# Expert outputs summed into one DRAM row per token by accumulating indirect transfers, in place of a gather at the end

## What was changed

Each row of x1 in DRAM gets eight more columns: its token number plus one, its two expert numbers and its two gates. They are computed in `route` and travel with the row. For each expert VectorE reads these columns of the loaded rows, picks the gate that belongs to this expert and the token number (a spare row number where the slot is empty), and multiplies the product by that gate as it takes it out of PSUM. GpSimd then adds each half of 96 rows to a DRAM tensor with one row per token, in place of SyncE's store; an expert's transfers start when those of the expert before have landed. That tensor is zeroed together with the other one, in 10 transfers for 32. At the end the sums are loaded in four plain transfers (1, 2, 3 and 3 tiles), added to the scaled x1 by VectorE (tile 0) and GpSimd (the others), and normalised as before. The rows of expert e + 2 are now loaded once the hidden values of e are done, and three tiles of x for two are loaded in the later group. The branch that isn't taken is left out here.

```diff
+    DP = D + 8
+    C_TOKEN, C_EXPERT, C_GATE = D, (D + 1, D + 3), (D + 2, D + 4)
+    YACC = sb("y", [128, TT, DP], XLo)
...
-    YG = sb("gathered_expert_out", [128, 4, 2, D], XHo)
-
-    XS = nc.dram_tensor("x1_by_expert", (E * TOK, D), f32, kind="Internal").ap()
...
+    SUM_ROWS = 1344
+    YSUM = nc.dram_tensor("expert_sums_by_token", (SUM_ROWS, D), f32, kind="Internal").ap()
+    FILLS = []
+    for rows, parts in ((XS[0:E * MS, :], 8), (YSUM, 2)):
+        flat = rows.rearrange("r d -> (r d)").rearrange("(p a b) -> p a b", p=MR, b=256)
+        n = flat.shape[1]
+        FILLS += [flat[:, n * i // parts:n * (i + 1) // parts, :] for i in range(parts)]
...
-        link(v.tensor_tensor(G1[:, 9, :], G1[:, 9, :], G1[:, 3, :], ALU.mult))
-        link(v.tensor_tensor(G1[:, 10, :], G1[:, 9, :], G1[:, 5, :], ALU.mult))
+        link(v.tensor_tensor(column(C_GATE[0]), G1[:, 9, :], G1[:, 3, :], ALU.mult))
+        link(v.tensor_tensor(column(C_GATE[1]), column(C_GATE[0]), G1[:, 5, :], ALU.mult))
...
-            for e in range(E):
-                for h in range(2):
-                    sp.dma_start(XS_1[e][:, h, :].rearrange("p (a b) -> p a b", b=256),
-                                 ZERO[:, :].unsqueeze(1).broadcast_to([MR, D // 256, 256])).then_inc(s_fill, 16)
+            for rows in FILLS:
+                sp.dma_start(rows, ZERO[:, :].unsqueeze(1).broadcast_to(list(rows.shape))).then_inc(s_fill, 16)
...
-            for t in range(TT - 2):
-                sp.dma_start(YACC[:, t, :], x_rows(t)).then_inc(s_xres[0], 16)
+            for t in range(TT - 3):
+                sp.dma_start(YACC[:, t, 0:D], x_rows(t)).then_inc(s_xres[0], 16)
             sp.wait_ge(s_block_products, 3 * len(blocks))
             load_w_out(1)
-            for t in range(TT - 2, TT):
+            for t in range(TT - 3, TT):
                 sp.wait_ge(s_w_out_lo, 2)
-                sp.dma_start(YACC[:, t, :], x_rows(t)).then_inc(s_xres[1], 16)
+                sp.dma_start(YACC[:, t, 0:D], x_rows(t)).then_inc(s_xres[1], 16)
...
-                    sp.wait_ge(s_expert_rows_turned, 4 * e + 4)
+                    sp.wait_ge(s_hidden_ready, e + 1)
                     sp.dma_start(XG[:, par, :, :], of(XS_1, e + 2)).then_inc(s_expert_rows_loaded[par], 16)
                     sp.wait_ge(s_down_products, 4 * e + 4)
                     sp.dma_start(WD[par][:, :, :], of(WD_D, e + 2)).then_inc(s_down_loaded[par], 16)
-                sp.wait_ge(s_expert_out, 4 * e + 4)
-                sp.dma_start(of(YS_1, e), YE[:, par, :, :]).then_inc(s_expert_out_kept[par], 16)
 
             with sp.Fori(0, E // 2 - 1) as i:
                 expert_dma(i, 0, False)
                 expert_dma(i, 1, False)
-            expert_dma(E // 2 - 1, 0, True)
-            expert_dma(E // 2 - 1, 1, True)
...
+            for i, (t0, n) in enumerate(YT_LOADS):
+                sp.dma_start(YT[:, t0:t0 + n, :], YSUM[1 + 128 * t0:1 + 128 * (t0 + n), :].rearrange("(t p) d -> p t d", p=128)
+                             ).then_inc(s_sums_loaded[i], 16)
...
-            def gather(ys):
-
-                for i in range(TT + 2):
-                    if i < TT:
-                        wait(pool, s_comb, i - 3)
-                        for c in range(2):
-                            g.indirect_dma_start(YG[:, i % 4, c, :], None, ys,
-                                                 bass.IndirectOffsetOnAxis(SLOT[:, c, i:i + 1], 0)).then_inc(s_rows_gathered[i % 4], 16)
-                    if i >= 2:
-                        t = i - 2
-                        pool.wait_ge(s_alpha, TT + t + 1)
-                        g.tensor_tensor(YACC[:, t, :], YACC[:, t, :], YG[:, t % 4, 0, :], ALU.add).then_inc(s_first, 1)
-
-            n_max = pool.value_load(NMAX[0:1, 0:1], min_val=0, max_val=TOK)
-            with pool.If(n_max <= MS):
-                gather(YS[0:E * MS, :])
-            with pool.If(n_max > MS):
-                pool.wait_ge(s_ost, 16 * E * (MT_MAX - 1))
-                gather(YS)
+            def add_rows(par, h, done):
+
+                g.indirect_dma_start(YSUM, bass.IndirectOffsetOnAxis(ROWT[:, par, h:h + 1], 0), YE[:, par, h, :], None,
+                                     compute_op=ALU.add).then_inc(done, 16)
+
+            for e in range(E):
+                wait(pool, s_expert_out_kept[1 - e % 2], 32 * ((e + 1) // 2))
+                for h in range(2):
+                    pool.wait_ge(s_expert_out, 4 * e + 2 * h + 2)
+                    add_rows(e % 2, h, s_expert_out_kept[e % 2])
...
+            for t in range(1, TT):
+                i = [j for j, (t0, n) in enumerate(YT_LOADS) if t0 <= t < t0 + n][0]
+                pool.wait_ge(s_sums_loaded[i], 16)
+                pool.wait_ge(s_alpha, t + 1)
+                g.tensor_tensor(YACC[:, t, 0:D], YACC[:, t, 0:D], YT[:, t, :], ALU.add).then_inc(s_comb, 1)
...
-            for i in range(TT + 3):
-                if i < TT:
-                    act.wait_ge(s_rows_gathered[i % 4], 32 * (i // 4 + 1))
-                    a_(YG[:, i % 4, 0, :], YG[:, i % 4, 0, :], ACT.Copy, scale=G1[:, 9, i:i + 1]).then_inc(s_alpha, 1)
-                if i >= 3:
-                    t = i - 3
-                    act.wait_ge(s_comb, t + 1)
-                    out = PS[:, 2 * (t % 2):2 * (t % 2) + 2, :].rearrange("p a b -> p (a b)")
-                    link(a_(out, YACC[:, t, :], ACT.Copy, accum_out=ST[:, t, 0:1]))
-                    link(a_(ST[:, t, 1:2], ST[:, t, 0:1], ACT.Copy, scale=-1.0 / D))
-                    link(a_(out, YACC[:, t, :], ACT.Square, bias=ST[:, t, 1:2], accum_out=ST[:, t, 2:3]))
-                    a_(ST[:, t, 50:51], ST[:, t, 2:3], ACT.Sqrt, scale=1.0 / D, bias=MISC[:, 284:285]).then_inc(s_std_ready, 1)
+            for t in range(TT):
+                if t == 0:
+                    act.wait_ge(s_first, 1)
+                wait(act, s_comb, t)
+                out = PS[:, 2 * (t % 2):2 * (t % 2) + 2, :].rearrange("p a b -> p (a b)")
+                link(a_(out, YACC[:, t, 0:D], ACT.Copy, accum_out=ST[:, t, 0:1]))
+                link(a_(ST[:, t, 1:2], ST[:, t, 0:1], ACT.Copy, scale=-1.0 / D))
+                link(a_(out, YACC[:, t, 0:D], ACT.Square, bias=ST[:, t, 1:2], accum_out=ST[:, t, 2:3]))
+                a_(ST[:, t, 50:51], ST[:, t, 2:3], ACT.Sqrt, scale=1.0 / D, bias=MISC[:, 284:285]).then_inc(s_std_ready, 1)
...
+            v.memset(YACC[:, :, C_GATE[1] + 1:DP], 0.0)
+            for t in range(TT):
+                v.tensor_scalar(YACC[:, t, C_TOKEN:C_TOKEN + 1], MISC[:, 285:286], float(128 * t), None, ALU.add)
...
+            v.tensor_scalar(SPARE[:, :], MISC[0:MR, 285:286], float(TOK), None, ALU.add)
+            link(v.memset(EC[:, :], float(E)))
+
+            def row_columns(par, done):
+
+                x = lambda c: XG[:, par, :, c:c + 1].rearrange("p h c -> p (h c)")
+                wait(dve, s_row_columns, done)
+                v.scalar_tensor_tensor(ROWM[:, 0, :], x(C_EXPERT[0]), EC[:, :], x(C_GATE[0]), ALU.is_equal, ALU.mult)
+                v.scalar_tensor_tensor(ROWM[:, 1, :], x(C_EXPERT[1]), EC[:, :], x(C_GATE[1]), ALU.is_equal, ALU.mult)
+                v.tensor_scalar(ROWU[:, :], x(C_TOKEN), 0.0, SPARE[:, :], ALU.is_equal, ALU.mult)
+                v.tensor_scalar(EC[:, :], EC[:, :], -1.0, None, ALU.add).then_inc(s_row_columns, 1)
+                dve.wait_ge(s_row_columns, done + 1)
+                v.tensor_tensor(ROWT[:, par, :], ROWU[:, :], x(C_TOKEN), ALU.add)
+                v.tensor_tensor(ROWG[:, par, :], ROWM[:, 0, :], ROWM[:, 1, :], ALU.add).then_inc(s_row_columns, 1)
+                dve.wait_ge(s_row_columns, done + 2)
 
 
             def expert_hidden(i, par):
                 e = 2 * i + par
+                wait(dve, s_expert_out_kept[par], 32 * i)
+                dve.wait_ge(s_expert_rows_loaded[par], 16 * i + 16)
+                row_columns(par, 2 * e)
...
-                    if j == 0:
-                        wait(dve, s_expert_out_kept[par], 16 * i)
-                    v.tensor_copy(YE[:, par, h, 512 * nn:512 * nn + 512], PS[0:MR, 6 + j % 2, :]).then_inc(s_expert_out, 1)
+                    v.tensor_scalar(YE[:, par, h, 512 * nn:512 * nn + 512], PS[0:MR, 6 + j % 2, :], ROWG[:, par, h:h + 1], None,
+                                    ALU.mult).then_inc(s_expert_out, 1)
...
+            dve.wait_ge(s_sums_loaded[0], 16)
+            dve.wait_ge(s_alpha, 1)
+            v.tensor_tensor(YACC[:, 0, 0:D], YACC[:, 0, 0:D], YT[:, 0, :], ALU.add).then_inc(s_first, 1)
+            for t in range(TT):
+                y = YACC[:, t, 0:D]
+                dve.wait_ge(s_std_ready, TT + t + 1)
+                v.reciprocal(ST[:, t, 51:52], ST[:, t, 50:51])
+                link(v.scalar_tensor_tensor(y, y, ST[:, t, 1:2], LNP[:, 2, :], ALU.add, ALU.mult))
+                v.scalar_tensor_tensor(y, y, ST[:, t, 51:52], LNP[:, 3, :], ALU.mult, ALU.add).then_inc(s_y_ready, 1)
```

(119 more changed lines are left out.)

## The program it belongs to

```python
    expert_id = g_sel[:, None] * EXPERTS_PER_GROUP + top_idx   # two experts for each token
    gate = jnp.sum(jax.nn.one_hot(expert_id, N_EXPERTS, dtype=jnp.float32) * p_exp[..., None], axis=1)
    y = jnp.zeros_like(x)
    for e in range(N_EXPERTS):
        g, u = jnp.split(x @ w_gate_up[e], 2, axis=-1)
        y = y + gate[:, e:e + 1] * ((jax.nn.silu(g) * u) @ w_down[e])
    return y
...
        tokens = layer_norm(DN_ALPHA * tokens + ffn, ln2_g[l], ln2_b[l])
```

## The kernel as it stood

| | |
|---|---|
| median of three runs | 1738.0 us |
| the profiled execution, its own time | 1743.86 us |
| its span in the profile | 1742.1 us |
| TensorE matmul busy | 1546.2 us (89%) |
| VectorE busy | 843.9 us (48%) |
| ScalarE busy | 513.8 us (29%) |
| GpSimd busy | 437.9 us (25%) |
| the 18 indirect gathers | 24.0 us busy, 1331 ns each |
| expert outputs stored | 16 transfers of 768 KB, 7.5 us to landing |
| mean granted TensorE clock | 0.942 |

### One profiled run, no edit

One profiled execution on the slowest core, in us unless ns is written; L12 is line 12 of the kernel. 1 busy time (PEld: TensorE's weight loads), 2 busy tenths in 40 slices (PEclk: granted clock), 3 DMA queues, 4 the chain that ended last, 5 costly groups with the idle time before them and its releaser, 6 DMA issues.

```text
span 1742.1 us, 24604 instructions
## 1 busy us (share of the span) xinstructions
PE 1546.2 (89%) x9886; PEld 1349.0 (77%) x9886; DVE 843.9 (48%) x1547; ACT 513.8 (29%) x945; POOL 437.9 (25%) x460
## 2 busy tenths in 40 slices
PE   5979999999999998989999998999980999999910
PEld 5977579999997666789898988999970777777700
DVE  4026809999996775322464555442461111111127
ACT  3234531211112664400555554110120311111125
POOL 1744425623330000023333332331103000000055
PEclk8999999999998999999999999999995899999965
DMA  5111011223225503643111111252036487677445
GB/s 181 35 30 28 24 43 46 77 89 92 89 91 160 170 25 122 218 129 93 42 39 37 41 46 58 97 196 91 1 145 232 158 256 256 221 260 251 157 152 192
DMA packets 137798, 203.39 MB, mean 117 GB/s; under 512 B 14868, under 2 KB 89108, under 8 KB 137696
## 3 DMA queue, kind: packets, MB, share of 16 engines
q1 hardware_dynamic: 132512, 183.09, 33.1%
q0 software_dynamic: 5184, 18.88, 3.1%
HBM read 148.61 MB, written 53.33 MB: 116 GB/s over the span
## 4 chain that ended last, share of the span: by engine, by line
PE 84%; POOL 5%; DVE 4%; DMA 3%; ACT 2%; issue 2%; SPq 0%; POOLq 0%; ACTq 0%; DVEq 0%
PE psum L520 17%; PE psum L521 16%; PE psum L522 16%; PE psum L1258 10%; PE psum L1279 6%; PE psum L1089 3%; PE psum L1079 2%; PE psum L1111 2%; PE psum L962 2%; PE psum L1060 2%; PE psum L1175 1%; PE psum L1250 1%; POOL gathered_expert_out L897 1%; POOL y L902 1%; POOL x_by_expert L885 1%
## 5 line engine op out<-in xcount | busy, mean ns | idle before, releaser
L520 PE MATMUL psum<-x_hi,ring_hi 128*128 128x384 f32 x768 | 259.0, 337 | 0.5 <-ACT v L1433 0.5
L522 PE MATMUL psum<-x_lo,ring_hi 128*128 128x384 f32 x768 | 256.5, 334 | 0.0
L521 PE MATMUL psum<-x_hi,ring_lo 128*128 128x384 f32 x768 | 256.5, 334 | 0.0
L855 POOL CAST ring_hi<-ring_raw 128x512 fp32r<-128x512 f32 x88 | 66.9, 760 | 613.8 <-PE psum L522 380.2
L520 PE MATMUL psum<-w_hi,x_hi 128*128 128x256 f32 x576 | 175.2, 304 | 6.3 <-DVE channel_vectors L1692 3.7
L1258 PEld LDWEIGHTS psum<-expert_rows_T,w_gate_up 128*128 128x128 f32 x1024 | 170.1, 193 | 8.5 <-issue 8.5
L1258 PE MATMUL psum<-expert_rows_T,w_gate_up 128*128 128x192 f32 x1024 | 171.9, 330 | 0.7 <-ACT expert_rows_T L1617 0.7
L521 PE MATMUL psum<-w_hi,x_lo 128*128 128x256 f32 x576 | 166.5, 289 | 0.0
L522 PE MATMUL psum<-w_lo,x_hi 128*128 128x256 f32 x576 | 166.2, 288 | 0.0
L520 PEld LDWEIGHTS psum<-x_hi,ring_hi 128*128 128x128 f32 x768 | 144.2, 188 | 1.7 <-ACT v L1433 0.7
L521 PEld LDWEIGHTS psum<-x_hi,ring_lo 128*128 128x128 f32 x768 | 144.2, 188 | 1.1
(11 more groups left out here) (317 smaller groups left out, 3042.4 us busy)
## 6 DMA issues: line engine op xcount, KB each, us to landing
w_gate_up<-in_w_gate_up SPq DMA_DIRECT2D x16, 2048.0 KB, 9.0
ring_raw<-in_w_in SPq DMA_DIRECT2D x64, 256.0 KB, 3.4
w_down<-in_w_down SPq DMA_DIRECT2D x16, 1024.0 KB, 6.4
x_by_expert<-zeros SPq DMA_DIRECT2D x32, 384.0 KB, 5.3
expert_rows<-x_by_expert SPq DMA_DIRECT2D x16, 768.0 KB, 11.1
y_by_expert<-expert_out SPq DMA_DIRECT2D x16, 768.0 KB, 7.5
gate_sigmoid<-sigmoid_out SPq DMA_DIRECT2D x15, 576.0 KB, 3.2
w_raw<-in_w_in SPq DMA_DIRECT2D x16, 512.0 KB, 4.2
```

The costliest lines, as they stand in the source:

```text
L520: nc.tensor.matmul(out, ah, bh, start=first, stop=False)
L521: nc.tensor.matmul(out, al, bh, start=False, stop=False)
L522: return nc.tensor.matmul(out, ah, bl, start=False, stop=last)
L855: link(g.tensor_copy(RHI[:, p_ % 2, :, :], RRAW[:, p_ % 2, :, :]))
```

## Measured

Change in run time: -1.1%.

The changed kernel took 1717.35 us (median of four, 1714.76 to 1722.3) beside 1738.6 us for the kernel before on the same chip: a ratio of 0.9886, interval 0.9869 to 0.9904. That is 21 us less. 1712 us was forecast, with a range of 1702 to 1730.

What follows compares the result with a forecast made beforehand. TensorE was taken to pace the experts and GpSimd the old tail of 77.1 us; a new tail of 49.6 us saves 27.5, less some 1.5 ahead of the routing: 26 us less, 1712 us, range 1702 to 1730.

Steps and rivals of the forecast that it cites:

- paced by GpSimd: Tail of the kernel before: GpSimd sets the pace with two gathers and an addition of 2.69 us in each tile.
- the experts would cost nothing more: During the experts: small VectorE operations and accumulating transfers lie beside TensorE, with 19 us for each expert, and cost nothing.
- The way to the other side: Experts: slow accumulating transfers, 23 us for each expert, lose some 60 us, ending at 1772 us; chance of slower 0.08.
- The 1.5 us expected for small operations ahead of the routing: Ahead of the routing: ten small operations and slightly longer rows add some 1.5 us to the path.
- last accumulating transfer, up to the issue of the load: Tail's start: issue and landing, 9 us, from 0.97 of issue, 5.06 of the plain store and 3 for reading sums.
- load of the first tile's sums: Tail, after the last accumulating transfer: loading the first tile takes 5.5 us, estimated from the plain store's 5.06.
- first addition: Tail, after the first tile's load: VectorE's addition takes 1.5 us.
- ScalarE's sums of nine tiles: Tail, layer norm: nine tiles at 2.96 us each, with 1.3 for a table, take 27.9 us.
- VectorE after ScalarE's last sums: Tail's end: only two VectorE passes remain once ScalarE has its last sums, 2.6 us.
- last store: End of the tail, after the last VectorE passes: the store takes 3.1 us.
- keep just ahead: Tail: GpSimd's eight additions, at 2.69 us each, stay just ahead of ScalarE.

## Review

### Why the forecast held, and where its sum was wrong

**Main cause.** In the kernel before, GpSimd issued 18 gathers after the last expert, and the two gathered rows of each token were combined by one scaling, one GpSimd addition and one VectorE pass for each tile of tokens. The change took the gathers, the scaling and that VectorE pass out of the tail, which fell from 77.1 to 56.1 us. Each part alone was measured. Against the changed kernel at 1716.2 us, the gathers put back alone cost 9.9 us (1726.1), and the old combination put back alone cost 12.2 us (1728.4, on another chip, where the kernel before took 1738.8). Together that is 22.1 us, beside the 22.7 us between the kernel before (1739.0) and the changed one on the first chip. Of the combination, scaling, addition and pass weren't measured apart. From the other side, plain loads in place of the gathers in the kernel before gained 7.8 us.

**Why both parts count.** It might seem that only the busier of two parallel engines sets the pace. But here a GpSimd addition and a VectorE pass held each other up: in the changed kernel a pass over one tile took 1.27 us alone and 3.25 to 3.29 beside an addition, and an addition took 2.33 us alone and 3.32 beside the passes. A pass and an addition together took 3.28 us there (two passes from 1686.76 to 1693.32), nearly the 3.60 of both alone. With the additions moved to VectorE every pass took 1.26 to 1.29 us. So the tail goes roughly by the sum of both engines' time alone. Counted with 1.27 for a pass, 2.33 for an addition and 0.95 for a gather's issue, from the first such instruction to the last pass:

| kernel | sum of the two engines | measured |
|---|---|---|
| before (27 passes, 9 additions, 18 gathers) | 72.4 us | 67.4 us |
| changed (19, 8, 0) | 42.8 us | 42.5 us |
| gathers put back alone (19, 8, 18) | 59.9 us | 55.0 us |
| combination put back alone (27, 9, 0) | 55.3 us | 52.6 us |
| before, plain loads (27, 9, 0) | 55.3 us | 53.2 us |
| changed, all additions on VectorE (27, 0, 0) | 34.3 us | 35.6 us |

The sums are estimates from these durations, and they put the six kernels into the measured order, with one tie. They are made after the fact and leave out the waits, so that the closest of them is close by luck too. In the two kernels with gathers they are 4.9 and 5.0 us too long, as a gather's issue and a pass partly overlap. The timeline of the kernel before shows one tile of it, and GpSimd's last addition:

```profile
1712.30 1.28 DVE L2042 SCALAR_TENSOR_TENSOR y<-gathered_expert_out,g,y 128x1024 f32<-128x1024 f32 x1 [2.23 <-POOL y L902]
...
1718.40 3.35 DVE L2042 SCALAR_TENSOR_TENSOR y<-gathered_expert_out,g,y 128x1024 f32<-128x1024 f32 x1 [2.24 <-POOL y L902]
...
1722.28 2.92 POOL L902 TENSOR_TENSOR y<-y,gathered_expert_out 128x1024 f32<-128x1024 f32 x1 [1.62 <-ACT gathered_expert_out L1653]
```

This tile took 6.1 us (1718.40 - 1712.30), where three passes, two issues and an addition are 8.0 alone, and VectorE waited for GpSimd 2.2 us in it. Until GpSimd's last addition ended at 1725.20 the kernel before was thus paced by GpSimd, as the forecast had it; VectorE then needed another 13.8 us for the passes that were left.

By the sums the change takes 29.6 us out of the tail; 24.9 us was measured, and about 4 us of it is given back, because the stretch starts 10.5 us after the last eviction and no longer 6.6: the sums have to be loaded before the first addition, where the gathers were themselves the first instructions of the stretch.

**Where the gain was expected, and the speed of the experts.** The forecast put the gain into the tail and held that the experts would cost nothing more. Right: TensorE was busy for 206.78 us of 210 in the middle experts, before 206.88, with each accumulating transfer landing in 7.2 us (median) and the two of an expert fitting into the 19 us that TensorE takes for it. The way to the other side, accumulating transfers too slow for that, didn't come about. The 1.5 us expected for small operations ahead of the routing can't be seen: the first expert's gate and up products start at 1355.73 us after and 1355.79 before.

**The terms of the tail.** The forecast added up 49.6 us and the trace has 56.1:

| term | forecast | measured |
|---|---|---|
| last accumulating transfer, up to the issue of the load | 9.0 us | 7.26 us |
| load of the first tile's sums | 5.5 us | 3.27 us |
| first addition | 1.5 us | 1.26 us |
| ScalarE's sums of nine tiles | 27.9 us | 28.97 us |
| VectorE after ScalarE's last sums | 2.6 us | 12.28 us |
| last store | 3.1 us | 3.11 us |

The step that failed is the one behind ScalarE's last sums, "then two VectorE passes, 2.6". It took ScalarE as the pace and VectorE as waiting for it, with passes of 1.28 us, while GpSimd's additions would "keep just ahead". They nearly did, with their eight in 24.3 us: ScalarE waited 0.3 us for them ahead of each of its last four tiles. But seven of VectorE's passes ran beside them and took 22.6 us in place of 8.9. VectorE fell behind, and 12.28 us of its passes were left when ScalarE had done, 9.7 more than forecast. With the eight additions moved to VectorE the tail took 49.2 us and the kernel 1711.1 us: adding work to the engine that set the end made it faster, since the passes then took 1.27 us each. The forecast missed the time by no more than 5.4 us because its first two terms were too long by 4.0 us together and the 1.5 us ahead of the routing didn't show. That the errors cancelled so far is luck. For the first term the forecast had put 3 us on top of a plain store for reading the sums, from no row; the accumulating transfer took 6.08 us to landing beside 5.06 for the plain store before.

The Trainium skill, "SBUF — State Buffer", section "Who interferes with whom", says that a VectorE instruction with two SBUF inputs contends with a GpSimd instruction that reads SBUF, and that the port pair which the two engines share is an exclusive lock. By that rule additions and passes should add up; the trace agrees in the main, with 1.27 us for a pass alone, 3.25 to 3.29 beside an addition, and 3.28 us for a pass and an addition together, a little under the 3.60 of both alone.

### What to carry to other kernels

Before you sum a stretch by its busiest engine, ask which engines slow each other in it; where the same VectorE instruction stands in the trace at 1.3 and at 3.3 us, look at what GpSimd does in the two moments, and reckon with the sum of their times rather than the longer one. Work can be moved from a tail in which TensorE is idle to where TensorE is busy: here a weighting and an accumulation during the experts cost TensorE nothing that shows (206.8 us busy of 210) and shortened the tail by 21 us. A GpSimd addition that looks free may be cheaper on VectorE itself: 1.22 us there, and the kernel was 5 us faster.

### What the runs showed of the hardware

An indirect gather's issue on GpSimd took 1.99 us where a VectorE pass of 1.28 us had just begun, and 0.94 us where it began ahead of the pass, as it did with VectorE idle. The pass that began beside the running issue, at 1714.88, took 1.28 us all the same. All are in the kernel before, in its timeline, of the late tail:

```profile
1712.30 1.28 DVE L2042 SCALAR_TENSOR_TENSOR y<-gathered_expert_out,g,y 128x1024 f32<-128x1024 f32 x1 [2.23 <-POOL y L902]
...
1712.41 1.99 POOL L897 DMA_INDIRECT gathered_expert_out<-y_by_expert,slot  x1
...
1714.71 0.94 POOL L897 DMA_INDIRECT gathered_expert_out<-y_by_expert,slot  x1 [0.30 <-issue]
1714.88 1.28 DVE L2049 SCALAR_TENSOR_TENSOR y<-y,ln_stats,ln_params 128x1024 f32<-128x1024 f32 x1
```

An accumulating indirect transfer of 96 rows of 4 KB took 1.41 us to issue, and in the middle experts the transfers of this kind used the DMA engines longer for each byte than the others did. The view of the transfers of the kernel after, from 1409 to 1619 us (queue, kind: packets, MB, share of 16 engines):

```profile
q1 hardware_dynamic: 16683, 43.25, 61.2%
q0 software_dynamic: 2464, 8.65, 20.8%
```

That is 2.4% of the engines' time in this stretch for each MB, against 1.4% for the plain ones. It cost nothing here, with a share of 0.82 for all transfers together; what it costs where transfers set the pace, no run here shows.
